# Opening of a projection stage: weight loads laid out in one run per partition, splits of two weights moved ahead, loads and splits reordered

### What does this kernel compute?

```
silu_c = jax.nn.silu(c)
silu_cc = jax.nn.silu(c_ctx)
mod_x = (silu_c @ w_mod[layer] + b_mod[layer])[:, None, :]
mod_c = silu_cc @ w_mod[layer] + b_mod[layer]
sh1, sc1, g1, sh2, sc2, g2 = jnp.split(mod_x, 6, axis=-1)
...
h_x = modulate(rmsnorm(x, attn_norm[layer]), sh1, sc1)
h_c = modulate(rmsnorm(ctx, attn_norm[layer]), csh1, csc1)
mix_x, mix_c = token_mixers(h_x, h_c, n_rows, w_in[layer], ...)
```

### What was edited?

The weights are stored so that each load reads one unbroken run per partition: `w_mod` as four arrays, one for each group, and each piece of the projection as an array of its own. Group 3 of `w_mod` gets a place of its own, the raw buffer of piece 3, so its load waits for nothing; the load of piece 3 waits for all four row products instead. The small columns `cols` are loaded first, and the context tokens and the table after all of `w_mod`. Piece 0 is loaded in two halves of k, each with its semaphore, and split half by half ahead of `h` on ScalarE and on VectorE. The next block's tokens are loaded between pieces 1 and 2. On ScalarE the splits of pieces 2 and 3 move into block 0; on VectorE the rest of piece 3 (the fourth weight) moves ahead of the convolution of V1. The computation is the same.

The diff, cut to its core:

```diff
-wst = [hi_space[1], hi_space[3], recb[...]]
+wst = [hi_space[1], hi_space[3], recb[...], w_raw[3]]
...
@@ SyncE
-                src = t["w_state"] if p < STATE_PIECES else t["w_own"]
-                sp.dma_start(w_raw[W_GROUP[p]][:, :, 0:c1 - c0], src[:, :, c0:c1]).then_inc(w_in[p], 16)
-            for g in range(3):
-                sp.dma_start(wst[g][:, :, :], t["w_mod"][:, :, 512 * g:512 * g + 512]).then_inc(wmod_in[g], 16)
-                if g == 0:
-                    sp.dma_start(col[:, :], t["cols"]).then_inc(col_in, 16)
+                sp.dma_start(w_raw[W_GROUP[p]][:, :, 0:c1 - c0], t[f"w_piece{p}"]).then_inc(w_in[p], 16)
+            sp.dma_start(col[:, :], t["cols"]).then_inc(col_in, 16)
+            for g in range(4):
+                sp.dma_start(wst[g][:, :, :], t["w_mod"][g]).then_inc(wmod_in[g], 16)
+                if g == 3:
                     sp.dma_start(xt[:, :, :], x_at[0]).then_inc(x_in, 16)
                     sp.dma_start(tab[:, :, :], t["table"][:, 0:2 * P]...).then_inc(tab_in, 16)
-            sp.wait_ge(row_full, 1)
-            sp.dma_start(wst[0][:, :, :], t["w_mod"][:, :, 3 * 512:4 * 512]).then_inc(wmod_in[0], 16)
-            load_w(0)
+            for half in range(2):
+                ks = slice(KD // 2 * half, KD // 2 * half + KD // 2)
+                sp.dma_start(w_raw[0][:, ks, :], t["w_piece0"][:, ks, :]).then_inc(w_first[half], 16)
...
             for p in range(1, STATE_PIECES):
+                if p == 3:
+                    sp.wait_ge(row_full, 4)
+                if p == 2:
+                    sp.wait_ge(turn_full, turn_no(-1, "H3"))
+                    sp.dma_start(xt[:, :, :], x_at[1]).then_inc(x_in, 16)
                 load_w(p)
...
-                if b < OWN:
+                if 0 < b < OWN:
                     sp.wait_ge(turn_full, turn_no(b - 1, "H3"))
@@ ScalarE
+            def split_first(half):
+                ks = slice(KD // 2 * half, KD // 2 * half + KD // 2)
+                act.wait_ge(w_first[half], 16)
+                act.activation(w_hi[0][:, ks, :], w_raw[0][:, ks, :], ACT.Copy).then_inc(w_first_split, 1)
             act.wait_ge(zeroed, 1)
-            stats(0)
-            act.wait_ge(heads_in, 32)
-            act.activation(nega[:, :], nega[:, :], ACT.Exp).then_inc(nega_a, 1)
             for g in range(4):
+                if g == 3:
+                    stats(0)
+                    split_first(0)
                 act.wait_ge(row_full, g + 1)
                 act.activation(mod_rows[:, 512 * g:512 * g + 512], PA[g][0:2, :], ACT.Copy).then_inc(row_out, 1)
-                if g == 2:
-                    split_w(0)
+            split_first(1)
             act.wait_ge(mod_done, 3)
             evac_h(0, 0)
             evac_h(0, 2)
             split_h(0)
-            for p in range(1, STATE_PIECES):
-                split_w(p)
+            act.wait_ge(heads_in, 32)
+            act.activation(nega[:, :], nega[:, :], ACT.Exp).then_inc(nega_a, 1)
+            split_w(1)
...
                 silu(b, "K0")
+                if b == 0:
+                    split_w(2)
                 silu(b, "K1")
                 if b < OWN:
                     evac_h(b + 1, 0)
+                if b == 0:
+                    split_w(3)
                 silu(b, "V0")
@@ VectorE
             scale_x(0)
-            rest_w(0, slice(0, KD // 2))
+            for half in range(2):
+                ks = slice(KD // 2 * half, KD // 2 * half + KD // 2)
+                dve.wait_ge(w_first_split, half + 1)
+                ins = dve.tensor_tensor(w_lo[0][:, ks, :], w_raw[0][:, ks, :], w_hi[0][:, ks, :], ALU.subtract)
+            ins.then_inc(w_done, 1)
             dve.wait_ge(mod_full, 1)
...
             evac_h(0, 1)
-            rest_w(0, slice(KD // 2, KD))
             evac_h(0, 3)
...
+                if b == 0:
+                    rest_w(3)
                 conv(b, "V1")
                 if b < OWN:
                     add_mods(2)
-                if b == 0:
-                    rest_w(3)
@@ inputs
-        "w_state": by_partition(np.concatenate(w_state, 1)), "w_own": by_partition(np.concatenate(w_own, 1)),
-        "w_mod": by_partition(i["w_mod"][0][:, :2 * D]), ...
+        **{f"w_piece{p}": by_partition(np.concatenate(w_state if p < STATE_PIECES else w_own, 1)[:, c0:c1]) for p, (c0, c1) in enumerate(W_PIECES)},
+        "w_mod": np.stack([by_partition(i["w_mod"][0][:, 512 * g:512 * g + 512]) for g in range(4)]), ...
```

More of the change, by code:

```diff
@@ L246, in stage_project @@
         recb = sb("recb", [P, TB, REC])
-        wst = [hi_space[1], hi_space[3], recb[:, :, :].rearrange("p t n -> p (t n)")[:, 0:KD * 512].rearrange("p (k n) -> p k n", k=KD)]
+        wst = [hi_space[1], hi_space[3], recb[:, :, :].rearrange("p t n -> p (t n)")[:, 0:KD * 512].rearrange("p (k n) -> p k n", k=KD), w_raw[3]]
         ytmp = sb("ytmp", [P, 8, BT])
@@ L279, in stage_project @@
             sem("tab_in"), sem("col_in"), sem("conv_in"), sem("heads_in"), sem("small_in"), sem("sel_in"))
-        wmod_in = [sem(f"wmod_in{g}") for g in range(3)]
+        wmod_in = [sem(f"wmod_in{g}") for g in range(4)]
         w_in = [sem(f"w_in{p}") for p in range(len(W_PIECES))]
         w_split, w_done = sem("w_split"), sem("w_done")
+        w_first, w_first_split = [sem(f"w_first{i}") for i in range(2)], sem("w_first_split")
         x_in, rec_out, ext_out = sem("x_in"), sem("rec_out"), sem("ext_out")
@@ L422, in _ @@
             for g in range(4):
-                pe.wait_ge(wmod_in[g % 3], 16 * (g // 3 + 1))
+                pe.wait_ge(wmod_in[g], 16)
                 for k in range(KD):
-                    mm = pe.matmul(PA[g][0:2, :], silu_c[:, :, k], wst[g % 3][:, k, :], start=k == 0, stop=k == KD - 1)
+                    mm = pe.matmul(PA[g][0:2, :], silu_c[:, :, k], wst[g][:, k, :], start=k == 0, stop=k == KD - 1)
                 mm.then_inc(row_full, 1)
@@ L748, in rest_w @@
                 g, n = W_GROUP[p], W_PIECES[p][1] - W_PIECES[p][0]
-                dve.wait_ge(w_split, p + 1)
+                dve.wait_ge(w_split, p)
                 ins = dve.tensor_tensor(w_lo[g][:, ks, 0:n], w_raw[g][:, ks, 0:n], w_hi[g][:, ks, 0:n], ALU.subtract)
@@ L2862, in shared_inputs @@
     made = {
-        "w_state": by_partition(np.concatenate(w_state, 1)), "w_own": by_partition(np.concatenate(w_own, 1)),
-        "w_mod": by_partition(i["w_mod"][0][:, :2 * D]), "w_gate_up": gate_up, "cols": np.concatenate([column(a) for a in cols], 1),
+        **{f"w_piece{p}": by_partition(np.concatenate(w_state if p < STATE_PIECES else w_own, 1)[:, c0:c1]) for p, (c0, c1) in enumerate(W_PIECES)},
+        "w_mod": np.stack([by_partition(i["w_mod"][0][:, 512 * g:512 * g + 512]) for g in range(4)]), "w_gate_up": gate_up, "cols": np.concatenate([column(a) for a in cols], 1),
         "w_mod_rest": i["w_mod"][0][:, 2 * D:].reshape(KD, P, MOD_PIECES, MODC).transpose(2, 0, 1, 3).reshape(MOD_PARTS, P, MODC),
```

### What does the profiler show before the change?

How to read it: one execution, slowest core, us unless ns; L and a number is a source line. 1 busy time by engine, 2 the same in 40 slices (tenths; PEclk the granted TensorE clock), 3 DMA queues, 4 the chain that set the end, 5 groups by cost and what they waited for, 6 DMA issues and landing times. The chain is left out here.

```text
span 1139.7 us, 19046 instructions; the slowest of 8 cores (1123.6 to 1139.7 us)
## 1 busy us (share of the span) xinstructions
PE 1001.0 (88%) x7266; PEld 878.3 (77%) x7266; DVE 631.7 (55%) x1361; ACT 526.7 (46%) x1109; POOL 220.9 (19%) x344
## 2 busy tenths in 40 slices
PE   3869999999999999998788498878898779999996
PEld 0168889899898988988677387767677539999995
DVE  0059564566655666335157758575558454545544
ACT  1164443443434434154244489978761334344342
POOL 0002202021020201202142183578442000000000
PEclk9979999999999999998888599999899889999998
DMA  8941524435254361537365254311132813545530
GB/s 240 270 146 43 181 67 165 137 105 195 57 176 130 108 199 56 195 112 261 115 202 163 103 150 132 97 54 56 57 134 90 281 50 106 209 167 192 196 129 37
DMA packets 67675, 158.58 MB, mean 139 GB/s; under 512 B 6753, under 2 KB 35201, under 8 KB 62466
## 3 DMA queue, kind: packets, MB, share of 16 engines
q1 hardware_dynamic: 67586, 157.38, 42.2%
HBM read 126.01 MB, written 31.34 MB: 138 GB/s over the span
## 5 line engine op out<-in xcount | busy, mean ns | idle before, releaser
L467 PE MATMUL acc<-h_hi,first_r 128*128 128x256 f32 x640 | 121.8, 291 | 3.6 <-DVE h_lo_r L744 3.6
L474 PE MATMUL acc<-w_hi_r,h_hi 128*128 128x512 f32 (+1 forms) x320 | 114.7, 358 | 0.0
L474 PE MATMUL acc<-w_hi_r,h_lo_r 128*128 128x512 f32 (+1 forms) x320 | 113.0, 353 | 0.0
L474 PE MATMUL acc<-w_lo_r,h_hi 128*128 128x512 f32 (+1 forms) x320 | 112.4, 351 | 0.0
L953 POOL TENSOR_TENSOR sq<-ytmp 128x512 f32<-128x512 f32 x20 | 23.3, 1163 | 451.8 <-ACT ytmp L620 451.6
L467 PEld LDWEIGHTS acc<-h_hi,first_r 128*128 128x128 f32 x640 | 104.1, 199 | 4.0 <-DVE h_lo_r L744 4.0
L2601 PE MATMUL ga<-h_hi,gu_hi 128*128 128x256 f32 x352 | 100.1, 284 | 4.0 <-DVE h_lo_r L2743 4.0
L2601 PE MATMUL ga<-h_lo_r,gu_hi 128*128 128x256 f32 x352 | 100.1, 284 | 0.0
L2601 PE MATMUL ga<-h_hi,first_r 128*128 128x256 f32 x352 | 99.9, 284 | 0.0
L620 ACT ACTIVATE ytmp<-ytmp 128x512 f32<-128x512 f32 x38 | 24.0, 632 | 158.7 <-DVE ytmp L814 158.7
L467 PE MATMUL acc<-h_hi,w_hi_r 128*128 128x256 f32 x320 | 91.7, 287 | 1.0 <-DVE w_lo_r L750 1.0
(11 more groups left out here) (330 smaller groups left out, 2473.0 us busy)
## 6 DMA issues: line engine op xcount, KB each, us to landing
records<-recb SPq DMA_DIRECT2D x9, 2832.0 KB, 11.5
first<-w_gate_up SPq DMA_DIRECT2D x22, 1024.0 KB, 6.5
mod_w<-w_mod_rest SPq DMA_DIRECT2D x128, 128.0 KB, 2.2
rin<-records SPq DMA_DIRECT2D x22, 512.0 KB, 4.1
wd<-w_down SPq DMA_DIRECT2D x22, 512.0 KB, 4.2
xt<-x_chain SPq DMA_DIRECT2D x7, 1024.0 KB, 7.1
w_hi<-w_mod SPq DMA_DIRECT2D x3, 2048.0 KB, 19.3
first<-records SPq DMA_DIRECT2D x22, 256.0 KB, 4.5
```

What stands on the lines that cost most here:

```text
L467: mm = pe.matmul(a[:, c * BT:(c + 1) * BT], w[:, k, at], h[:, k, :], start=k == 0 and n == 0, stop=k == KD - 1 and n == 2)
L474: mm = pe.matmul(a[:, 0:GROUP_COLS[g]], h[:, k, tok], w[:, k, :], start=k == 0 and n == 0, stop=k == KD - 1 and n == 2)
```

### What were the times without the change?

| what | value |
|---|---|
| time, median of 3 runs | 1137.5 us (1137.41 to 1143.3) |
| profiled execution | 1141.54 us; the slowest core, core 3, spans 1139.7 us |
| spans of the 8 cores | 1123.6 to 1139.7 us |
| TensorE busy | 1001.0 us (88%) |
| VectorE, ScalarE, GpSimd busy | 631.7 (55%), 526.7 (46%), 220.9 us (19%) |
| DMA moved by core 3 | 158.58 MB, 139 GB/s in the mean |
| TensorE's mean granted clock, core 3 | 0.949 |

### What was expected?

Bound by TensorE, 88% busy, with its largest hole before K0, set by the opening loads. K0 13.2 us earlier plus 3.2 in block 0 gives 16.4, so 1137.5 falls to 1121.1 us; range 1115 to 1131.

### Did it help?

Run time went down by 1.2%.

| what | before | the change |
|---|---|---|
| median of 4 runs each on the same chip, us | 1140.4 | 1126.66 |
| ratio, 95% interval | | 0.9884 [0.9848, 0.9919] |
| profiled execution, us | 1141.54 | 1124.5 |
| slowest core, its span, us | core 3, 1139.7 | core 5, 1122.7 |
| K0 of block 0, mean of the 8 cores (least to most) | 67.4 (62.8 to 69.0) | 53.9 (52.5 to 54.6) |

What follows compares the result with a forecast made beforehand.

Steps and rivals of the forecast that it cites:

- the middle of the two bounds: Opening loads: halfway between unchanged landings (18.2, 53.5) and 374 GB/s (8.5, 33.7): group 0 at 13.4, piece 0 at 43.6.
- The rival that runs make no difference: Opening loads: piece 0 still lands at 53.5, K0 only 3.6 us earlier, time 1130.7; chance 0.19.
- the cover named for the second 2.29 of VectorE: Bias to K0: ScalarE and TensorE also set the 7.20 us, so VectorE's freed 2.29 counts nothing; uncovered, up to 2.3 gain.
- The first rival: Ahead of K0: TensorE's row products become the bound, group 0 at 8.5, K0 18.1 us earlier, time 1116.2; chance 0.17.
- the 3.2 us: Block 0, TensorE's waits: gain of 1.0 (piece 1's low half), 0.9 (next `h`) and narrow columns from 1.7 to 0.4.
- The 1.3 us at the narrow columns: Block 0: TensorE's wait for the narrow columns was to fall from 1.7 to the 0.4 of block 2.
- K0's slow start: Start of block 0: granted clock 0.50 from 68 to 72, left as it is in the forecast.
- The prediction's clock: Ahead of K0: TensorE idle 11.9 us in place of 13.0, so no clock change was counted.
- nothing counted; up to 4.4 us if the values' transposes are reached first: Block 0: piece 3's rest ahead of V1's convolution delays V1's values by 4.42 us, but S0 and S1 do not read them.
- The prediction's last sign: Changed profile: if K0 is early and the end is not, waits in block 0 or later would name the engine.
- no load queued worse: Opening loads, rival: 185 GB/s held throughout, K0 8.1 us later, block 0's 3.2 lost, time 1145.6; chance 0.04.
- K0's slow clock did not last longer: Block 0, rival: clock 0.50 lasts 12 us longer, 6 of the 16.4 us go, time 1127; chance 0.05.

Runs made afterwards that it cites:

- `short_runs`: The change with every weight row padded by 16 values, so runs are 2 KB and lie 2112 bytes apart; ratio 0.9865 [0.9797, 0.9933].
- experiment 5: The change with VectorE's second half of piece 0 moved behind the bias and the first part of `h`; median 1119.82 us, ratio 0.9813 [0.9739, 0.9886].
- experiment 6: The change with VectorE's rest of piece 3 back behind V1's convolution and the next modulation terms; ratio 0.9833 [0.975, 0.9916].
- `rest3_back`: The kernel of experiment 6: the change with the rest of piece 3 back behind V1's convolution; ratio 0.9833 [0.975, 0.9916].
- experiment 7: The change with the earlier bias, plus either piece 3's rest back (ratio 0.9896) or two modulation products ahead of V1's convolution (0.9802, median 1121.74 us).
- `bias_rest3_back`: The change with both the earlier bias and piece 3's rest back behind V1's convolution; ratio 0.9896 [0.9828, 0.9963].
- `own_rows`: The change with each `w_mod` group in its own array, rows of 2048 values, only 512 read (2 KB runs, 8 KB apart); profiled execution 1132.4 us.

### Why was the prediction right, and which term was wrong?

**The loads.** Right in place, a little too careful: the middle of the two bounds gave group 0 at 13.4 and piece 0 at 43.6; on core 5 they were there at 11.8 and 41.4. The rival that runs make no difference would have had group 0 at 18.2 and piece 0 at 53.5. By the rule behind it (the Trainium skill, DMA: Bandwidth & Descriptors, Specifications, 512 B) runs of 2 KB are long enough; `short_runs` agrees with that, and K0 moved all the same. What the prediction took for the cause, the length of the run, was not it; short runs far apart were. So that the middle of two bounds came out within 2.2 us is in part luck. The Trainium skill, DMA: Bandwidth & Descriptors, Latency and other measured facts, tells of copies that slow down as the row pitch from partition to partition grows in powers of two, from 207 GB/s at 512 KiB to 103 at 4 MiB, and that 4 KiB of padding cures it and 192 bytes do not. No run here has such a pitch; 64 KB between partitions cost nothing with long runs, and 64 bytes of padding helped in part.

**The path to K0.** Step by step, forecast and core 5: products end 43.3 and 41.90; row 3 copied 43.9 and 42.52; second half split 45.7 and 44.33; subtracted 48.0 and 46.64; K0 55.2 and 53.76. The difference is 1.4 us all the way, and it is group 0's arrival. From bias to K0 the forecast 7.20 is the measured 7.20, so the cover named for the second 2.29 of VectorE held; with those 2.29 back in it, the stretch is 7.07 (experiment 5). (The 3.5 us that the prediction reads between the end of group 3 and the copy of row 3 are 58.86 - 55.43 = 3.43; nothing hangs on it.) The first rival's bound was right and its size not: TensorE's rows, not the loads, release the second split (row 3 is copied at 42.52, the half was there at 41.4), but group 0 came at 11.8 and not at 8.5. In the mean K0 is 13.5 us earlier, 13.2 were forecast.

**Block 0.** Here is the step that failed. Up to the copy the 3.2 us came, though not as they were added up: L535 starts 44.0 after K0 in the mean, 47.2 before. Two of the three waits are gone, with piece 1's rest done at 65.4, 11.7 after K0 in place of 16.2. The 1.3 us at the narrow columns are no gain: TensorE waits about as much longer at the copy, 1.6 to 2.3 us on the eight cores (0.4 to 0.8 before), because VectorE is late there in either order. About 1.0 (an estimate, half of the difference) came from less time at 0.50 between K0 and the copy, 4.0 us in the mean and 6.0 before: K0's slow start, which the prediction had left as it was, is 0.8 shorter, and the early stretches of three cores are gone.

Behind the copy block 0 lost 2.6 of it again (10.8 from L535 to block 1's K0, 8.2 before), so that it is only 0.6 us shorter. The prediction's clock counted the pause ahead of K0 and nothing for one inside block 0; there the stretch at 0.50 came, 6.4 us in the mean (0.9 before). For the moved rest of piece 3, "nothing counted; up to 4.4 us if the values' transposes are reached first" held for the waits: the view shows none for these transposes, and the copy comes as early with the move as without. But without it (experiment 6) seven cores have no such stretch, and block 0 falls from 54.8 to 52.0. So the move costs 2.8 us, and it costs them by the clock. The prediction's last sign, that block 0's waits would name the engine, did not hold; the granted clock named the cause. That the wait at the copy brings the stretch on is argued from its place: TensorE stands for 2.3 us in all at the two places in the change, 1.9 of them at the copy, and for 2.5 in `rest3_back`, 0.7 of them there. Its length alone does not decide (core 0 of the kernel before had the stretch behind a wait of 0.4 at the copy, core 7 of `rest3_back` had none behind 1.4), and what does stays open.

**The clock and the rest.** K0's slow start stayed: 0.50 up to 57.6 on core 5, up to 74.3 on core 3 before. On the two slowest cores the sum is 14.6 (K0) less 0.2 (block 0) and 2.6 that lie behind block 1, where nothing was edited: together 17.0 of span. In the mean of the spans it is 13.46 + 0.59 + 1.76 = 15.8. Those last terms were not in the forecast, and are not explained here; that the 15.8 of the profiles come so near the 16.4 forecast, with 2.6 us of block 0 missing, is in part their luck. The slowest core of each profile is the one with the lowest granted clock, as the view of the cores shows for before and for the change, each beside a core at a higher one:

```profile
core 3: 1139.7 us, clock 0.949
core 4: 1124.6 us, clock 0.962
```
```profile
core 5: 1122.7 us, clock 0.950
core 6: 1109.5 us, clock 0.958
```

Cores of one execution lie 13 us apart, so 5 us at block 1 (experiment 7) can get lost in the time; that this is the reason is not shown. Part of them went behind block 1: in the profiles of the change and of `bias_rest3_back` the mean of the spans falls by 2.4 us (1115.2 to 1112.8) where block 1 starts 5.2 earlier. None of the other rivals came: no load queued worse, and K0's slow clock did not last longer, though block 0 got a slow stretch of its own.

### What carries over to other kernels?

Read a load's landing by the last report of its end, not by its rate: a DMA share of 1.00 at 185 GB/s went with reports that lay 9 us apart, and packing what one load reads close together cured it without a byte less. A wait that is won ahead of a late engine can come back at the next place where that engine is waited for: 1.3 us here. And when a step is moved on a busy engine, the sum of the waits is not the whole price: here it stayed nearly the same, and a stretch at half clock took 2.8 us back. A short stop of TensorE late in a block can cost more than its length when a stretch at half clock follows (argued here, not shown), so look at the granted clock behind each new wait.

### What was not expected of the hardware?

Short runs are not slow: 2 KB runs 2112 bytes apart load almost as evenly as runs of 16 KB (group 0 complete at 12.8 and 11.8 us). At 4096 and 8192 bytes apart, with nothing in between read by anyone, the last report comes 4.0 and 9.8 us behind the first on the cores of the table, and K0 5 and 12 us later in the mean (59.2 and 65.7 against 53.9). 64 bytes more per row help group 0 (14.7), but hardly group 3 (there at 45.5 on that core; 31.5 in the change, 47.6 in `own_rows`). Why the distance has this effect no run here shows.
